# One query-weight slab held on chip in place of three, and the default DMA scratch size, in a two-layer decoder trunk

**Profiler page.** How to read it: one execution, slowest core, us unless ns; L and a number is a source line. 1 busy time by engine, 2 the same in 40 slices (tenths; PEclk the granted TensorE clock), 3 DMA queues, 4 the chain that set the end, 5 groups by cost and what they waited for, 6 DMA issues and landing times.

```text
span 1593.1 us, 18219 instructions
## 1 busy us (share of the span) xinstructions
PE 1149.6 (72%) x6364; PEld 446.4 (28%) x6364; DVE 1067.3 (67%) x2691; ACT 563.3 (35%) x1781; POOL 570.8 (36%) x516
## 2 busy tenths in 40 slices
PE   7995577785668876776557876778565867767766
PEld 6771133350113532342112433335111211111112
DVE  3468987669996356656997536767899554444444
ACT  0503366232333245422333326523334323333331
POOL 0004444443443334434443422444443333433330
PEclk9996778996668978897777997899667866666667
DMA  9248999999999999999999999999999999999991
GB/s 368 91 159 356 421 410 411 411 420 420 421 421 381 419 418 421 420 420 420 421 421 377 419 417 420 390 407 419 421 421 421 412 421 421 422 421 421 422 421 58
DMA packets 93341, 620.59 MB, mean 390 GB/s; under 512 B 10048, under 2 KB 10560, under 8 KB 27712
## 3 DMA queue, kind: packets, MB, share of 16 engines
q0 software_dynamic: 73728, 536.90, 81.4%
q1 hardware_dynamic: 19520, 82.52, 13.1%
HBM read 618.33 MB, written 1.05 MB: 389 GB/s over the span
## 4 chain that ended last, share of the span: by engine, by line
DMA 34%; DVE 30%; PE 25%; ACT 7%; issue 3%; POOL 1%; SPq 0%; DVEq 0%; POOLq 0%; ACTq 0%
DMA ring<-in_rows,ids 33%; DVE ring L998 14%; PE acc L480 8%; PE bank L731 3%; PE bank L631 3%; PE bank L776 3%; PE bank L514 2%; DVE wb L1276 2%; DVE part_id L1328 1%; ACT diag L821 1%; ACT L816 1%; PE bank L764 1%; DVE top_i L1283 1%; ACT act_w L818 1%; DVE top_i L1273 1%
## 5 line engine op out<-in xcount | busy, mean ns | idle before, releaser
L480 PE MATMUL acc<-ring,diag 64*64 64x512 f32 x4096 | 719.0, 810 | 350.6 <-ACT diag L821 348.4
L454 POOL DMA_INDIRECT ring<-in_rows,ids x512 | 570.6, 1114 | 976.2 <-PE acc L480 811.3
L998 DVE CUSTOM_DVE_ANT_0 ring<-ring,xc 128x1024 f32<-128x1024 f32 x512 | 616.4, 1223 | 388.1 <-DMA ring<-in_rows,ids 385.6
L816 ACT ACTIVATE gel<-pre 128x1 f32<-128x1 f32 x512 | 103.4, 202 | 843.5 <-DVE pre L998 830.2
L480 PEld LDWEIGHTS acc<-ring,diag 64*64 64x64 f32 x4096 | 145.4, 163 | 875.3 <-ACT diag L821 767.2
L821 ACT ACTIVATE diag<-cst,act_w 128x64 f32<-128x64 f32 x512 | 178.1, 348 | 16.7
L818 ACT ACTIVATE act_w<-gate,gel 128x1 f32<-128x1 f32 x512 | 150.7, 294 | 16.7
L631 PE MATMUL bank<-wring,hT 128*128 128x512 f32 x128 | 60.5, 618 | 6.1 <-DVE hT L1035 5.3
L776 PE MATMUL bank<-wring,hT 128*128 128x512 f32 x128 | 59.0, 607 | 0.7 <-DVE hT L1035 0.7
L731 PE MATMUL bank<-hT,held 128*128 128x128 f32 x384 | 46.3, 281 | 7.7 <-DVE hT L1032 7.7
L731 PEld LDWEIGHTS bank<-hT,held 128*128 128x128 f32 x384 | 44.6, 195 | 15.2 <-DVE hT L1032 10.4
(11 more groups left out here) (234 smaller groups left out, 1013.7 us busy)
## 6 DMA issues: line engine op xcount, KB each, us to landing
wring<-in_w_out SPq DMA_DIRECT2D x16, 1024.0 KB, 12.5
wring<-in_w_gate SPq DMA_DIRECT2D x16, 1024.0 KB, 13.8
wring<-in_w_in SPq DMA_DIRECT2D x16, 978.0 KB, 9.6
ring<-in_rows,ids POOLq DMA_INDIRECT x512, 14.9
ring<-in_w_in SPq DMA_DIRECT2D x8, 978.0 KB, 15.5
held<-in_w_query SPq DMA_DIRECT2D x6, 1024.0 KB, 10.5
wring<-in_w_query SPq DMA_DIRECT2D x4, 1024.0 KB, 12.6
wring<-in_w_ple SPq DMA_DIRECT2D x4, 1024.0 KB, 13.6
```

Of the source, the lines that this page charges most:

```text
L454: pool.indirect_dma_start(out=ring[:, n % RING, :], out_offset=None, in_=rows, in_offset=bass.IndirectOffsetOnAxis(ap=ids[:, w % 2, k:k + ...
L480: last = pe.matmul(acc[rows_of(c), r, :], diag[rows_of(r), j, :], ring[rows_of(r), j, D:][:, cols_of(c)], start=False, stop=True, skip_gro ...
L816: act.activation(gel[:, j:j + 1], pre[:, j:j + 1], ACT.Gelu).then_inc(gelued, 1)
L998: dve.tensor_tensor_reduce(out=u, in0=u, in1=xc[:, step % 2, :], scale=1.0, scalar=0.0, op0=ALU.mult, op1=ALU.add, accum_out=pre[:, j:j + ...
```

**Timings so far.**

- time, median of 3 runs: 1594.96 us (1593.99 to 1598.76)
- profiled execution, its own time: 1594.96 us
- span of the profile: 1593.1 us
- busy: PE, DVE, POOL, ACT: 1149.6, 1067.3, 570.8, 563.3 us
- moved by DMA: 620.59 MB, mean 390 GB/s
- share of the gathers' queue / of the loads' queue: 81.4% / 13.1%
- chain that ended last: DMA 34%, DVE 30%, PE 25%

**Task.**

```python
def peer_ffn(h, w_query, sub_keys, expert_u, expert_v):
    # h (1,256,1024), 8 heads, 128 sub-keys a side, top 16, 16384 experts
    def chunk(xc):                                   # 128 tokens
        q = (xc @ w_query).reshape(c, PEER_HEADS, 2, half)
        scores = jnp.einsum('chpd,hpnd->chpn', q, sub_keys)
        s1, i1 = lax.top_k(scores[:, :, 0], PEER_TOPK)
        s2, i2 = lax.top_k(scores[:, :, 1], PEER_TOPK)
        ...                                          # top 16 of the 256 sums
        u = expert_u[ids]
        pre = jnp.einsum('chkd,cd->chk', u, xc)
        act = gate * jax.nn.gelu(pre, approximate=False)
        return jnp.einsum('chk,chkd->cd', act, expert_v[ids])
```

```python
def reference(...):
    h = x
    for i in range(DEPTH):                           # 2
        h = h + token_mixer(rms_norm(h, norm_mix_g[i]), ...)
        h = h + peer_ffn(rms_norm(h, norm_ffn_g[i]), peer_w_query[i], ...)
        h = h + per_layer_embedding(h, p[i], w_ple[i], ple_norm_g[i], w_ple_gate[i])
    return rms_norm(h, final_norm_g)
```

**Patch.**

`held` shrinks from three slabs to one: only the first slab of a layer's query weights is kept for both tiles, and the other three go through `wring` for each tile, each waiting for its slot there. The load of `held` is issued ahead of the second slab. Apart from that, the program is built with the default size of the scratch memory that dynamic DMAs use for their descriptors, where before it was set to 2048 bytes. The arithmetic is unchanged.

```diff
-HELD = 3
 REST_LOADS = [("latent", 0)] + [("out", k) for k in range(KT // 2)] + \
-             [("query", k) for k in range(HELD, KT // 2)] + [("keys", 0)]
+             [("query", k) for k in range(1, KT // 2)] + [("keys", 0)]
...
-        held = sb("held", [P, HELD, WSLOT])
+        held = sb("held", [P, WSLOT])
...
-        held_in = [sem(f"held_in{i}") for i in range(HELD)]
+        held_in = sem("held_in")
...
-                if (kind, k, t) == ("query", HELD, 0):
+                if (kind, k, t) == ("query", 1, 0):
                     if l:
                         sp.wait_ge(ids_ready, CHUNKS * TILES * l)
-                    for i in range(HELD):
-                        load(held[:, i, :].rearrange("p (a n) -> p a n", a=2), source["query"](l, i), held_in[i])
+                    load(held[:].rearrange("p (a n) -> p a n", a=2), source["query"](l, 0), held_in)
...
-                    if k < HELD and t == 0:
-                        next_of(held_in[k], 16)
-                    w = held[:, k, :] if k < HELD else weights()
+                    if k == 0 and t == 0:
+                        next_of(held_in, 16)
+                    w = held if k == 0 else weights()
...
-                    if k >= HELD:
+                    if k:
                         release(last)
...
-    nc = bacc.Bacc("TRN2", target_bir_lowering=False, num_devices=1, dynamic_dma_scratch_size=2048)
+    nc = bacc.Bacc("TRN2", target_bir_lowering=False, num_devices=1)
```

**Predicted.** The prediction took DMA transfers as the limit from the fourth slice to the last but one. Four reloads add 10.0 us to the kernel before, start and scratch nothing: 1605 us, between 1599 and 1611 us.

**Outcome.** Change in run time: +0.65%.

| | before | after |
|---|---|---|
| median | 1594.96 us (1591.04 to 1598.76) | 1605.84 us (1603.75 to 1609.55) |
| ratio, 95% interval | 1 | 1.0065 (1.005 to 1.0082) |
| span of the profile | 1593.1 us | 1603.6 us |

The change costs 0.65%, 10.4 us (8.0 to 13.1) by the ratio; the two medians are 10.9 us apart. The page after first: part 2 (DMA share and GB/s in 40 slices of 40.1 us), part 3 (queue: packets, MB, share of 16 engines), and two waits of POOL.

What follows compares the result with a forecast made beforehand.

Steps and rivals of the forecast that it cites:

- The price of the bytes: Second tile of each layer, about 290 and 1050 us: four extra loads of 1.049 MB at 421 GB/s add 10.0 us.
- The order of requests: Weight ring, 12 loads where there were 4: only the added bytes were priced, with no term for slots or later requests.
- The start: First slices, queues half empty at 91 and 159 GB/s: slabs requested well over 10 us ahead of use, so nothing added.
- the stretch with the DMA engines at nine tenths or more: Fourth slice to last but one: transfers are the limit, mostly 405 to 422 GB/s; added bytes there are not hidden.
- The scratch: Descriptor memory for GpSimd's gathers: the larger size gives nothing back, as 811.3 us of waiting is for slots.
- The rival that was set against it: Slices at 381, 377, 390 and 407 GB/s, 5.1 MB short, absorb the extra 4.2 MB: 1595 us; within 0.3%, chance 0.08.

**Why the prediction was right.**

The prediction was 1605 us; 1605.84 us were measured. It priced the change by its added bytes alone, and the runs bear this out. Some of its readings on the way were loose or wrong without touching the sum; they are named below.

**The main cause.** The change loads two 1 MB slabs of query weights again for the second tile of each layer, 4.2 MB in all, in a stretch in which the 16 DMA engines run at their ceiling, and nothing hides a byte there. The kernel took 1.0065 times as long (1.005 to 1.0082), 10.4 us more. The kernel before, with nothing added but these four loads, took 1.0071 times as long (1.0045 to 1.0097), 11.3 us.

**The price of the bytes.** The sum was 4 x 1.049 MB at the 421 GB/s that the saturated slices show, 10.0 us. The traces agree to the place: the ends of the four steps (two tiles in each of two layers) lag by 5.9, 4.3, 10.3 and 10.0 us, a step up of about 5 us in each stretch that holds a pair of reloads. The mean rate over the span stayed at 389.5 and 389.6 GB/s while the bytes grew by 0.68%. The Trainium skill, "DMA: Bandwidth & Descriptors", section "Where 436 GB/s comes from", puts the ceiling of the 16 ports of the on-chip memory at 435 GB/s; the 421 GB/s here lie just under it. The same section says that for transfers between main memory and on-chip memory the main memory's side binds, at about 358 GB/s; the trace of this kernel, which runs on one core, does not agree with its 421 GB/s, and the measurement decides.

**The order of requests.** The prediction added nothing for the two more slots that each tile takes in the weight ring. Right: with the kernel before given these slots, each filled by a load of 8 KB, the keys were requested at 308.8 us in place of 296.2 and the time was 1595.55 us, ratio 1.0003 (0.9993 to 1.0014). In the changed kernel the slabs still land in time, too. What TensorE waited for ahead of the matmuls of the query projection (us, times) is VectorE and no load:

```profile
its engine sat idle before it (us, times) until:
  DVE hT L1030: 20.3, 6
  issue: 7.3, 9
```

**The start.** Nothing was added for the first tile, whose slabs now go through the ring one by one: each was said to be requested well over its landing time of 10 us ahead of its use. The rows that the prediction named for this show no time of a request; the timelines of the changed kernel do. Three slabs are requested from 72.90 us on within 10.81 us, and TensorE begins with them at 95.55 us:

```profile
72.90 10.81 SPq L429 DMA_DIRECT2D wring<-in_w_query  x3
...
95.55 10.88 PE L729 MATMUL bank<-hT,wring 128*128 128x128 f32 x96
```

The windows around it agree, over 42 us from 62 us on, before and after (busy us of PE, PEld, DVE, ACT and POOL, then clock, DMA share, GB/s):

```profile
62.00:104.00 42.00, 37.66 (x221) 28.13 (x220) 23.57 (x63) 7.57 (x20) 0.00 (x0) 0.96 0.41 156
```

```profile
62.00:104.00 42.00, 37.66 (x218) 28.13 (x218) 23.62 (x63) 7.78 (x21) 0.00 (x0) 0.96 0.39 132
```

TensorE is busy for the same 37.66 us while DMA moves less. The first gather is issued at 123.43 us in place of 123.00. One reading was wrong here: the stretch with the DMA engines at nine tenths or more does not begin with the fourth slice, which has eight tenths and 356 GB/s, but with the fifth. No added load falls into the fourth, so the sum is not touched.

**The scratch.** The prediction gave nothing for it, because GpSimd, which issues the gathers, was seen waiting for free slots (811.3 us before) and not for room. With one slab held and the scratch of before, the time was 1606.2 us, beside 1605.84 us with the default size; the intervals allow a difference of some 4 us, so a small effect is not excluded.

**The rival that was set against it**: that slices under 421 GB/s (381, 377, 390, 407) would take the new bytes, for 1595 us. It did not happen, but the reason given, that the DMA engines were busy there too, was loose: windows of the kernel before show a share of 0.96 and 0.95 in two of them, where full slices have 1.01.

```profile
478.00:518.00 40.00, 34.87 (x152) 13.49 (x150) 23.90 (x57) 14.02 (x40) 12.10 (x10) 0.87 0.96 381
...
837.00:876.00 39.00, 30.41 (x137) 9.90 (x130) 30.22 (x66) 14.83 (x46) 12.95 (x12) 0.79 0.95 375
```

The better reason is the place. These gaps lie around 500 and 850 us, and the reloads are requested at about 292 and 1054 us, so they could not fill them. These slices have 397, 364, 398 and 408 GB/s after the change, about as before. The gap at 996 to 1036 us (share 0.98) is over before the reload is requested. Only the slice at 407 GB/s, from 1036 us on, holds a reload, and there was no gap in it to fill: the share of the DMA engines is 1.00 over 1036 to 1076 us, and 407 GB/s, before the change and after it.

What stays open: with no slab of query weights held on chip, six more loads cost 17.4 us (12.1 to 22.6) where the bytes make 14.9, which the interval doesn't tell from proportion.

**What to carry to other kernels.**

Where the profile shows the DMA engines at their ceiling over the whole stretch, price a change by the bytes it adds there, divided by the rate of the full slices; here that gave 10.0 us for a measured 10.4, and on-chip memory is worth the reloads that it saves. Slots and order of requests can be told from bytes by a run that keeps the requests and shrinks the loads. Here this worked with 8 KB loads to one partition; six loads of 128 KB to 16 partitions cost 7.0 us of their own and would have misled. Before counting on an idle gap for new bytes, look whether their requests fall into it; here none did.

**What the runs showed of the hardware that was not expected.**

A load of 128 KB to 16 of 128 partitions cost the kernel about four times its bytes. Six such loads in the saturated stretch cost 7.0 us (4.9 to 9.3), 1.2 us each (0.8 to 1.6), where 0.131 MB / 421 GB/s is 0.31 us; loads of one partition and 8 KB at the same places cost nothing that could be measured (ratio 1.0003). In the 20 us from 300 us on, just behind the first request for a second tile (296.8 us), the DMA engines moved 380 GB/s at a share of 1.02; with the small ones in their place it was 418 GB/s at 1.01. The wide loads of 1 MB cost what their bytes make: with nothing added but four of them, 11.3 us (7.2 to 15.5) for 10.0.

The Trainium skill, "SBUF — State Buffer", section "Door 1: The DMA port swizzle", says that DMA bandwidth depends on how many of 16 ports the partitions reach; by its table partitions 0 to 15 reach 4 of them. An estimate from that page is 16 / 4 x 0.31 us = 1.25 us for such a load, if nothing else moves in that time, and the measured 1.2 us (0.8 to 1.6) agree. No run here varied which partitions a load went to, nor spread the same bytes over more of them, so the ports as the cause were argued and not shown.
